# Hybrid encoder layer with PEER experts on 8 cores: steps of attention, expert search and final scaling rearranged

### What is the reference?

```python
h   = x + W_out[ GLA(n1(x)) ++ DilatedAttn(n1(x)) ]   # n1: RMS norm with gain
x'  = h + PEER(n2(h))
out = RMSNorm_final(x')
# PEER, for each token and each of 8 heads:
s = einsum(q, sub_keys)                     # two halves, 128 scores each
sc, si = top_k(s, 16)                       # best 16 of each half
cand = sc[0][:, None] + sc[1][None, :]      # 16 x 16 sums
top_sc, top_ci = top_k(cand, 16)            # 16 experts of 16384
experts = si[0][top_ci // 16] * 128 + si[1][top_ci % 16]
a = gelu(x . expert_u[experts]);  y = sum(softmax(top_sc) * a * expert_v[experts])
```

### What was edited?

- `scores(3)` moves from behind the second aq0 tile to behind the last gr1 tile.
- In the tile ak[1], `turn_heads(1)`, `pair_b(0)` and `pair_c(0)` each stand two k steps later.
- GpSimd adds the probabilities only for pairs 0, 3, 5 and 6; for 1, 2, 4 and 7 TensorE does it in six products.
- `across_halves` for n2 moves behind the first key scores, the inverse on VectorE behind the first eight ids of block 0, and the root on ScalarE to just ahead of the scaling of n2.
- The first eight experts come from the sums of the best eight with the best eight (64 in place of 256), ahead of the search for the second eight of each half. The second eight come from all 256 sums, as before.
- At the end VectorE multiplies both banks by the gain beside the squares; then VectorE scales the first half, ScalarE the second, and ScalarE issues the output of the second.

```diff
+POOL_SUMS = (0, 3, 5, 6)
@@ SyncE
-            for i in range(2):
-                sp.wait_ge(s_final, i + 1)
-                sp.dma_start(out[:, BLOCK * i:BLOCK * (i + 1)], x_out[:, BLOCK * i:BLOCK * (i + 1)]).then_inc(s_out, 16)
+            sp.wait_ge(s_final, 1)
+            sp.dma_start(out[:, 0:BLOCK], x_out[:, 0:BLOCK]).then_inc(s_out, 16)
@@ GpSimd
-            for a in range(PAIRS - 1):
-                if a == ALONE:
+            for n, a in enumerate(POOL_SUMS):
+                if n == 2:
...
-                if a:
-                    pool.wait_ge(s_values, a)
+                if n:
+                    pool.wait_ge(s_values, POOL_SUMS[n - 1] + 1)
@@ ScalarE
-                if m == M_Q + 1:
-                    root(r2, s_n2_inverse, 1, s_n2_rms)
...
                     if m == KEY_Q[b] and b == 0:
+                        root(r2, s_n2_inverse, 1, s_n2_rms)
                         eng.wait_ge(s_n2_rms, 1)
...
             root(r_f, s_f_inverse, 1, s_f_rms)
+            eng.wait_ge(s_f_rms, 1)
+            eng.wait_ge(s_gained, 2)
+            nc.scalar.activation(x_out[:, BLOCK:2 * BLOCK], x_out[:, BLOCK:2 * BLOCK], ACT.Copy, scale=r_f).then_inc(s_final_2, 1)
+            eng.wait_ge(s_final_2, 1)
+            eng.dma_start(out[:, BLOCK:2 * BLOCK], x_out[:, BLOCK:2 * BLOCK]).then_inc(s_out, 16)
@@ TensorE
-                elif m == M_AK[1] and k == 5:
+                elif m == M_AK[1] and k == 7:
                     turn_heads(1)
...
-                    if m == M_AK[a + 1] and k == (7 if a else 3):
+                    if m == M_AK[a + 1] and k == (7 if a else 5):
                         pair_b(a)
-                    if m == M_AK[a + 1] and k == (14 if a else 10):
+                    if m == M_AK[a + 1] and k == (14 if a else 12):
                         pair_c(a)
...
-                elif m == M_AQ0[1]:
+                elif m == M_GR1[3]:
                     scores(3)
...
-                if a < PAIRS - 1:
-                    pe.wait_ge(s_prob_sum, a + 1)
+                if a in POOL_SUMS:
+                    pe.wait_ge(s_prob_sum, POOL_SUMS.index(a) + 1)
...
-                if m == M_Q + 1:
-                    pe.wait_ge(s_h_square, 2)
-                    across_halves(ss, s_square_folded)
...
                         last.then_inc(s_key_scores, 1)
+                        if b == 0:
+                            pe.wait_ge(s_h_square, 2)
+                            across_halves(ss, s_square_folded)
@@ VectorE, route(b)
-                sixteen(*((tk_in[:, c], tk_cut[:, c], val[:, c], idx[:, c]) for c in range(2)))
+                searches = [(tk_in[:, c], tk_cut[:, c], val[:, c], idx[:, c]) for c in range(2)]
+                best_eight(searches)
+                link.mark(nc.vector.tensor_copy(idx_f[:, :, 0:EIGHT], idx[:, :, 0:EIGHT]))
+                few = pair_cut[:, 0:EIGHT * EIGHT]
+                link(nc.vector.tensor_tensor(few.rearrange("p (a b) -> p a b", b=EIGHT), val[:, 0, 0:EIGHT].unsqueeze(2).broadcast_to([P, EIGHT, EIGHT]),
+                                             val[:, 1, 0:EIGHT].unsqueeze(1).broadcast_to([P, EIGHT, EIGHT]), ALU.add))
+                if b:
+                    dve.wait_ge(s_top_exp, b)
+                apart()
+                link(nc.vector.max(top[:, 0:EIGHT], few))
+                apart()
+                link(nc.vector.max_index(place[:, 0:EIGHT], top[:, 0:EIGHT], few))
+                expert_ids(b, 0)
+                if b == 0:
+                    dve.wait_ge(s_square_folded, 1)
+                    inverse(psum[:, 4, BLOCK - 1:BLOCK], D, r2, s_n2_inverse)
+                next_eight(searches)
...
@@ VectorE, the end
+            dve.wait_ge(s_gain_rows, 2)
+            for i in range(2):
+                c = slice(BLOCK * i, BLOCK * (i + 1))
+                dve.wait_ge(s_x2_square, i + 1)
+                nc.vector.tensor_tensor(x_out[:, c], psum[:, H_BANKS[i]], gain_f_t[:, c], ALU.mult).then_inc(s_gained, 1)
             dve.wait_ge(s_x2_folded, 1)
             inverse(psum[:, 4, BLOCK - 1:BLOCK], D, r_f, s_f_inverse)
             dve.wait_ge(s_f_rms, 1)
-            dve.wait_ge(s_gain_rows, 2)
-            for i in range(2):
-                c = slice(BLOCK * i, BLOCK * (i + 1))
-                nc.vector.scalar_tensor_tensor(out=x_out[:, c], in0=psum[:, H_BANKS[i]], scalar=r_f, in1=gain_f_t[:, c],
-                                               op0=ALU.mult, op1=ALU.mult).then_inc(s_final, 1)
+            dve.wait_ge(s_gained, 1)
+            nc.vector.tensor_scalar(x_out[:, 0:BLOCK], x_out[:, 0:BLOCK], r_f, None, ALU.mult).then_inc(s_final, 1)
```

More of the change, by code:

```diff
@@ L1095, in _ @@
                             pe.wait_ge(s_q_t, b)
-                        else:
+                        if b == 1:
                             pe.wait_ge(s_n2_inverse, 1)
@@ L1283, in apart, with best_eight @@
                 dve.sem_inc(s_apart, 1)
-            def sixteen(*searches):
+            def best_eight(searches):
                 found = []
@@ L1289, in sixteen @@
                     apart()
-                    found.append(link.mark(nc.vector.max(best[:, 0:8], values)))
-                removed = []
+                    found.append(link.mark(nc.vector.max(best[:, 0:EIGHT], values)))
                 for (values, cut, best, where), n in zip(searches, found):
@@ L1294, in sixteen, with next_eight @@
                     apart()
-                    removed.append(link.mark(nc.vector.match_replace(cut, best[:, 0:8], values, LOW)))
+                    last = link.mark(nc.vector.max_index(where[:, 0:EIGHT], best[:, 0:EIGHT], values))
+                link.after(last)
+            def next_eight(searches):
+                removed, found = [], []
                 for values, cut, best, where in searches:
                     apart()
-                    link.mark(nc.vector.max_index(where[:, 0:8], best[:, 0:8], values))
-                found = []
+                    removed.append(link.mark(nc.vector.match_replace(cut, best[:, 0:EIGHT], values, LOW)))
                 for (values, cut, best, where), n in zip(searches, removed):
@@ L1302, in sixteen @@
                     apart()
-                    found.append(link.mark(nc.vector.max(best[:, 8:16], cut)))
+                    found.append(link.mark(nc.vector.max(best[:, EIGHT:TOPK], cut)))
                 for (values, cut, best, where), n in zip(searches, found):
@@ new lines, in route @@
+                if b:
[9 more added lines that the diff above has]
+                next_eight(searches)
+                link.mark(nc.vector.tensor_copy(idx_f[:, :, EIGHT:TOPK], idx[:, :, EIGHT:TOPK]))
@@ L1331, in route @@
                 link(nc.vector.tensor_tensor(pair_sum.rearrange("p (a b) -> p a b", b=TOPK), val[:, 0].unsqueeze(2).broadcast_to([P, TOPK, TOPK]),
                                              val[:, 1].unsqueeze(1).broadcast_to([P, TOPK, TOPK]), ALU.add))
-                if b:
-                    dve.wait_ge(s_top_exp, b)
-                link.mark(nc.vector.tensor_copy(idx_f, idx))
-                for c in range(2):
-                    values = pair_cut if c else pair_sum
-                    c8 = slice(EIGHT * c, EIGHT * (c + 1))
-                    if c:
-                        apart()
-                        link(nc.vector.match_replace(pair_cut, top[:, 0:EIGHT], pair_sum, LOW))
-                    apart()
-                    link(nc.vector.max(top[:, c8], values))
-                    apart()
-                    link(nc.vector.max_index(place[:, c8], top[:, c8], values))
-                    expert_ids(b, c)
+                apart()
@@ L1348, in route @@
+                link(nc.vector.match_replace(pair_cut, top[:, 0:EIGHT], pair_sum, LOW))
+                apart()
+                link(nc.vector.max(top[:, EIGHT:TOPK], pair_cut))
+                apart()
+                link(nc.vector.max_index(place[:, EIGHT:TOPK], top[:, EIGHT:TOPK], pair_cut))
+                expert_ids(b, 1)
                 if b == 0:
@@ L1560, in _ @@
                     gained_h(i, e)
-            dve.wait_ge(s_square_folded, 1)
-            inverse(psum[:, 4, BLOCK - 1:BLOCK], D, r2, s_n2_inverse)
             for b in range(2):
```

22 lines of the change are left out of this document (11 added, 11 removed).

### What does the profiler show before the change?

How to read it: one execution, slowest core, us unless ns; L and a number is a source line. 1 busy time by engine, 2 the same in 40 slices (tenths; PEclk the granted TensorE clock), 3 DMA queues, 4 the chain that set the end, 5 groups by cost and what they waited for, 6 DMA issues and landing times.

```text
span 780.3 us, 6838 instructions; the slowest of 8 cores (775.1 to 780.3 us)
## 1 busy us (share of the span) xinstructions
PE 579.0 (74%) x2678; PEld 312.5 (40%) x2678; DVE 360.6 (46%) x606; ACT 141.0 (18%) x186; POOL 200.8 (26%) x171
## 2 busy tenths in 40 slices
PE   7999999999999999999820455556555555566665
PEld 6885665787786769644310111111111111111111
DVE  4965575353123442365799873343334343333100
ACT  5835463321133211012110100000000000000100
POOL 0110011000000000002638375444444344444000
PEclk8999999999999999999965765556566556555899
DMA  8997666978786679996999999999999999999995
GB/s 255 329 335 249 206 195 205 311 250 280 247 275 214 212 223 325 335 333 227 304 341 340 336 331 332 336 337 343 326 330 343 336 338 336 325 337 343 336 320 209
DMA packets 32722, 231.84 MB, mean 297 GB/s; under 512 B 3937, under 2 KB 4081, under 8 KB 4785
## 3 DMA queue, kind: packets, MB, share of 16 engines
q0 software_dynamic: 19152, 137.37, 52.4%
q1 hardware_dynamic: 13106, 93.86, 37.0%
q10 hardware_dynamic: 432, 0.17, 0.1%
HBM read 230.86 MB, written 0.52 MB: 297 GB/s over the span
## 4 chain that ended last, share of the span: by engine, by line
PE 47%; another core or an unknown queue 17%; DVE 15%; DMA 12%; issue 4%; POOL 2%; ACT 2%; DVEq 0%; POOLq 0%; ACTq 0%
PE psum L775 7%; DMA late<-peer_u,vbuf 6%; DMA ring_more<-peer_v,vbuf 5%; PE psum L1140 5%; DVE ring L1577 4%; DVE late L1577 4%; PE psum L747 3%; PE psum L797 3%; PE psum L748 3%; PE psum L749 3%; PE psum L715 3%; PE psum L717 3%; PE psum L716 3%; PE psum L786 2%
## 5 line engine op out<-in xcount | busy, mean ns | idle before, releaser
L1140 PE MATMUL psum<-ring,late 128*64 128x512 f32 x328 | 126.4, 916 | 130.4 <-DMA ring<-peer_v,vbuf 87.4
L1140 PEld LDWEIGHTS psum<-ring,late 128*64 128x64 f32 x328 | 27.4, 186 | 230.4 <-DMA ring<-peer_v,vbuf 140.5
L472 POOL DMA_INDIRECT ring<-peer_v,vbuf x41 | 72.6, 1772 | 103.8 <-PE psum L1140 70.4
L1577 DVE SCALAR_TENSOR_TENSOR late<-late 128x2048 f32<-128x2048 f32 x27 | 61.7, 2290 | 73.7 <-DMA late<-peer_u,vbuf 73.7
L1577 DVE SCALAR_TENSOR_TENSOR ring<-ring,late 128x2048 f32<-128x2048 f32 x23 | 52.5, 2290 | 58.4 <-DMA ring<-peer_u,vbuf 58.4
L1161 DVE TENSOR_TENSOR w_parts<-ring,w_parts 128x2048 fp32r<-128x2048 f32 x23 | 52.7, 2292 | 56.9 <-ACT w_parts L484 56.8
L1140 PE MATMUL psum<-ring_more,late 128*64 128x512 f32 x112 | 43.7, 928 | 30.2 <-DMA ring_more<-peer_v,vbuf 30.2
L681 ACT ACTIVATE vbuf<-vbuf 128x16 f32<-128x16 f32 x4 | 0.9, 216 | 301.7 <-DVE late L1577 275.9
L484 ACT CAST w_parts<-ring 128x2048 fp32r<-128x2048 f32 x24 | 45.6, 1900 | 42.9 <-PE psum L732 17.7
L715 PE MATMUL psum<-act,w_parts 128*128 128x512 f32 (+1 forms) x128 | 49.2, 384 | 0.0
L1577 DVE SCALAR_TENSOR_TENSOR ring_more<-ring_more,late 128x2048 f32<-128x2048 f32 x14 | 31.9, 2290 | 31.7 <-DMA ring_more<-peer_u,vbuf 31.7
(11 more groups left out here) (244 smaller groups left out, 921.0 us busy)
## 6 DMA issues: line engine op xcount, KB each, us to landing
ring<-weights SPq DMA_DIRECT2D x69, 1024.0 KB, 10.8
late<-weights SPq DMA_DIRECT2D x7, 1024.0 KB, 12.7
ring<-x_t SPq DMA_DIRECT2D x4, 1024.0 KB, 19.3
ring<-x_tok SPq DMA_DIRECT2D x4, 1024.0 KB, 9.1
ring_more<-weights SPq DMA_DIRECT2D x4, 1024.0 KB, 17.7
ring<-gate_w SPq DMA_DIRECT2D x1, 1024.0 KB, 32.9
late<-sub_keys POOLq DMA_DIRECT2D x1, 1024.0 KB, 11.7
ring<-peer_v,vbuf POOLq DMA_INDIRECT x41, 51.6
```

The lines of the kernel that those rows point to most:

```text
L472: pool.indirect_dma_start(buffer(n), None, peer_u if what == "u" else peer_v, bass.IndirectOffsetOnAxis(experts[:, r:r + 1], 0)).then_inc( ...
L1140: last = nc.tensor.matmul(psum[OWN * e:OWN * (e + 1), H_BANKS[i]], spread[:, b % 2, k], v_rows[:, BLOCK * c:BLOCK * (c + 1)], start=False, ...
L1577: nc.vector.scalar_tensor_tensor(out=row, in0=row, scalar=1.0, in1=n2, op0=ALU.mult, op1=ALU.mult, accum_out=dots[:, r:r + 1]).then_inc(s_ ...
```

### How long did it take before?

| | us |
|---|---|
| median of 3 runs (lowest, highest) | 778.55 (778.29, 779.13) |
| the profiled execution | 782.16 |
| its span on the slowest core, core 4 | 780.3 |
| spans of all cores | 775.1 to 780.3 |

### Faster or slower?

Faster: a run takes 1.0% less time than it did.

The changed kernel takes 771.04 us (median of 823.26, 771.47, 770.61 and 769.56), the kernel before 778.42 (median of four) in the same comparison, which is 7.4 us more. The undisturbed executions of the changed kernel, the last three and one more of 769.81, have a mean of 770.4 against 778.5 for before: a ratio of 0.9895, 95% interval 0.9878 to 0.9912, so 8.2 us or 1% less. Forecast were 771.4, which is 7.1 less, and a range of 769.0 to 774.2.

What follows compares the result with a forecast made beforehand. The first gather's moment plus a constant was taken to set the time. Terms of 1.6 + 0.9 + 0.9 + 0.5 + 2.4 = 6.3 us, 0.1 at the end and part of a clock gain gave -7.1: 771.4 us, range 769.0 to 774.2.

Steps and rivals of the forecast that it cites:

- The moment of the first gather plus a constant: Whole kernel: time is the first gather's issue plus a fixed gather part, 414 to 415 us to the span's end.
- the hole: DMA engines idle between last weights and first gathered rows, some 6 us; forecast to shrink to some 3.
- Rival 1: Weight stream is DMA-bound and does not move, so the gain stops at 5.6 us: 772.9; chance 0.08.
- Rival 2: TensorE's moved steps only trade waits; search and normaliser alone stay, -2.9 - 0.1: 775.6 us; chance 0.06.
- Rival 3: Second output half lands late on ScalarE's queue, at 12.5 us: 781.8, slower from 9.2 on; chance 0.03.
- Rival 4: Slowest core had lost its clock in timed runs and upper bounds hold: -9.2, 769.4 us; chance 0.06.
- Scores: Moving scores(3) between other tiles removes TensorE's idle gap at av1's first tile: 1.6 us saved.
- turn_heads and pair 0: In tile ak[1], two k steps later hide TensorE's waits for exponentials and heads' rows: 0.9 us, 0.2 wait left.
- Sums of pairs 1 and 2: Attention pairs: TensorE's sums in place of GpSimd's save some 0.55 us twice, 1.1; pair 4 costs 0.25.
- Search: Ahead of the first gather, first eight ids from 64 sums: 2.4 us saved, bounds 1.6 and 2.6.
- The normaliser: n2's products across halves leave the q tiles for behind the first key scores, these 0.5 us earlier.
- The end: Output halves scaled on VectorE and ScalarE at once but sharing DMA engines: 0.1 us, bounds -0.2 and 0.65.

Runs made afterwards that it cites:

- delay: The changed kernel with 24 extra 128 x 128 matmuls that compute nothing just ahead of the first key scores; 779.8 us, ratio to before 0.9966.
- the new search alone: The kernel before with only the new search for the first eight ids; 797.64 us against 799.46 of the kernel before.
- made-up ids: The changed kernel with expert ids made up from h ahead of the search, so other experts; 787.74 us against 792.15 of the changed kernel.
- old search: The changed kernel with the search as before, all 16 of each half and 256 sums ahead of the first ids; 777.82 us, ratio to before 0.9937.
- GpSimd's sums: The changed kernel with GpSimd adding the probabilities of pairs 0 to 6 again; 776.4 us, ratio to before 0.9916.
- first four experiments: The changed kernel with old search, scores(3) behind aq0, GpSimd's sums of pairs 0 to 6, or delay: 777.82, 777.27, 776.4, 779.8 us; kernel before 782.69.

### Why was the prediction right, and where a size was off?

**What sets the time.** "The moment of the first gather plus a constant" held as long as the DMA engines idle ahead of the gathered rows: a delay of 5.56 us cost about 5.3, the new search alone brought the first gather 2.41 forward on every core and the mean span 2.4 down, and made-up ids, 13 us earlier, brought only 3.1 to 4.4, as the hole was then closed. The hole shrank by a third and not by half, 2.2 us on the mean of the cores where 2.9 were forecast. Rival 1 (weights do not move) is refuted by the trace: on core 4 the last weights ended near 362.9 before and the engines are at 0.00 from 356 after, with the gathered rows 10 us earlier, more than the 5.6 which it allowed. Rival 2 (waits traded) is refuted by the stretches, none of which took a wait back. Rival 3 fails on the second half's landing on ScalarE's queue, 2.5 us and not 9.2. Rival 4 (9.2 less) was not reached; the undisturbed mean is 8.2 less.

**The terms.** Scores 1.6, measured 1.5. turn_heads and pair 0: 0.9, by difference 1.05; the wait for the heads' rows kept 0.3, not 0.2. Sums of pairs 1 and 2: 1.1, measured 1.0; pair 4 0.25, measured 0.24. Search 2.4, measured 2.41. The normaliser was put at 0.5 and gave 0.7: from the start of the first q tile to that of the third are 4.12 us on core 3 before and 3.49 after, so the products between them had cost 0.63, near the 0.61 of their row, which the prediction took for some 0.5. The end was put at 0.1 and is worth 0.25. Sum of the stretches 6.4 ahead of the first gather, where 6.3 were forecast.

**The clock.** Forecast was 1.7 us more on some cores, "the gap gone, the fall gone". With the gap the stretch had a clock of 0.87 on 2, 4 and 7 of 8 cores in three undisturbed profiles, and 1.6 us more of time; without it on none of 32 in four (changed, old search, GpSimd's sums, delay). Two more undisturbed cores with the gap, in the search-alone profile, kept it, and 20 more without the gap, in the other profiles of the changed kernel and its variants, had it in full. The undisturbed executions fell by 8.2, which is 1.5 above the 6.4 + 0.25 of the other terms and so what a slowest core with the fallen clock would give; the mean spans fell by 7.2 and 7.6, 0.6 and 1.0 above, and 1.6 on half of the cores is 0.8. Both fit the clock, but the timed executions have no record of this stretch, so it is an inference.

**What was luck.** The forecast took 7.1, between 6.4 without the clock and 8.1 with it. That 771.04 lies 0.4 from it is in part luck, since this median counts an execution of 823.26; the undisturbed ones stand at the upper of the two sums, so the fallen clock had too little weight in the forecast.

**The constant itself** was the step that was too sure. I expected 414 to 415 us from the first gather to the end of the span again, from two cores whose values happen to be the highest; the other six of the same profile have 412.4 to 413.6. The first profile after has 409.0 to 412.2, which is why its slowest span fell by 11.4 and not by 7 or 8. The kernel before had 409.1 to 412.3 in its second profile, core by core from its own rows, and the chip of the first four experiments gave 412 to 417 to kernels with the same gathers. The rate of the transfers goes with it: from 400 to 740 us all eight cores moved 336 GB/s in the first profile of before, 338 to 339 in its second, and 337 to 339 in the first one of the changed kernel, and 2 or 3 GB/s in 336 over 407 us are 2.4 to 3.6 us. The length belongs to chip and execution: it does not answer to the first gather, but one profile does not give it to better than 3 us. What sets the rate was not looked for. Whether the changed kernel shortens it by the 0.8 us seen side by side is not settled.

### What carries over to other kernels?

Find the stretch in which the transfer engines idle between two streams that each fill them, and count only what closes it: here each microsecond of search, wait or product ahead of the first gather was about one microsecond of the end, and once the hole was closed, 3 to 4 us further on, an earlier start brought nothing more. When a consumer takes results in parts, compute for the first part only what it needs; the best eight of a sum of two sorted lists need the best eight of each. And compare kernels by stretches of the trace that repeat (here to 0.1 us over all undisturbed cores) and by the mean over cores, where the slowest core's total scatters by 1 to 3 us.

### What did the runs show of the hardware?

- An idle gap of 1.6 us on TensorE, behind 1.6 us of short products, was followed by the lower level of its clock (0.50 granted from 143 to 145 us, 1.2 GHz) on 13 of 26 undisturbed cores and not on the others, with the same instructions; where it fell, 1.6 us were lost. Without the gap it fell on none of 52.
- The first rows of the first indirect gather move 1.7 us after the start of its issue on some cores and 2.6 to 3.0 on others in the same execution (first profiles of the kernel before and of the changed one); what decides it was not looked for.
- A maximum of eight costs 0.43 us on 256 elements and 0.23 on 64, an index search 0.42 and 0.22. Searching the key scores in the matmul's bank directly brought the first gather 0.44 us forward against copying them first (19.15 in place of 19.59 from h).
- Six products of TensorE in place of GpSimd's two additions saved 0.5 us for each of two pairs whose sums stood in the chain (pairs 1 and 2), and cost 0.24 where they did not (pair 4).
